# A hybrid encoder block on one core: a shrinking token lead, h of five tiles kept on chip, longer packets for x and the attention's values

## The diff under test

Four things change. The lead of the tokens, which pace adds while the dots stand still at a block's end (at 256 and at 512), was held until the next 128 dots were done and then dropped to zero; it now shrinks in proportion over those 128 dots. The h of tiles 0, 1, 2, 4 and 6 (both tiles of block 0, the first of each later block) is copied by ScalarE from the on-chip h1 to h_cur, and neither stored to DRAM nor loaded from it; the other three tiles are stored singly. The transposed x lies in DRAM so that one partition's part of a block is one run of 8 KB, and not 8 of 1 KB. The attention's values lie in DRAM by head pair and partition: they are read in runs of 1 to 4 KB, where it was 512 bytes, and stored in runs of 512 bytes, where it was 2 KB.

```diff
@@ pace
-        ready = dots[s] - P - LAG + ahead if dots[s] < P * NT else toks[-1] + 4
+        lead = ahead * max(0, P - dots[s] % T) // P
+        ready = dots[s] - P - LAG + lead if dots[s] < P * NT else toks[-1] + 4
@@
+DIRECT = [0, 1] + [TT * b for b in range(1, NB)]
@@ build
-        d_fv = dram("d_fv", SEQ, 512)
+        d_fv = dram("d_fv", 4, P, NT, P)
@@
+        def here(engine, n):
+            if n in DIRECT:
+                engine.wait_ge(s_hd, DIRECT.index(n) + 1)
+            else:
+                engine.wait_ge(s_h[n % 3], 16 * len([m for m in range(n % 3, n + 1, 3) if m not in DIRECT]))
@@ sync
-                sp.dma_start(xTs[b], xT[:, b * T:(b + 1) * T].rearrange("(k p) t -> p k t", p=P)).then_inc(s_xT, 16)
+                sp.dma_start(xTs[b], xT[b]).then_inc(s_xT, 16)
@@ (the same for xTm[b])
-                sp.dma_start(vh[b][:, par, 0:W // P, :], d_fv[0:W, i * P:(i + 1) * P]
-                             .rearrange("(k p) d -> p k d", p=P)).then_inc(s_vh[par], 16)
+                sp.dma_start(vh[b][:, par, 0:W // P, :], d_fv[i, :, 0:W // P, :]).then_inc(s_vh[par], 16)
@@ ln_ of sync
-                if tt == TT - 1:
-                    sp.wait_ge(s_h1, TT * (b + 1))
-                    sp.dma_start(d_h1[b * T:(b + 1) * T, :].rearrange("(t p) d -> p t d", p=P), h1).then_inc(s_h1st, 16)
+                n = TT * b + tt
+                if n not in DIRECT:
+                    sp.wait_ge(s_h1, n + 1)
+                    sp.dma_start(d_h1[n * P:(n + 1) * P, :], h1[:, tt, :]).then_inc(s_h1st, 16)
@@ experts of scalar
-                    if s == FETCH[n]:
-                        act.wait_ge(s_h1st, 16 * (n // TT + 1))
+                    if s == FETCH[n] and n not in DIRECT:
+                        act.wait_ge(s_h1st, 16 * (n // TT))
@@ fv of scalar
-                        act.dma_start(d_fv[t0:t0 + P, :], fvs[b][tt]).then_inc(s_fvst, 16)
+                        act.dma_start(d_fv[:, :, TT * b + tt, :].rearrange("i p c -> p i c"),
+                                      fvs[b][tt].rearrange("p (i c) -> p i c", i=4)).then_inc(s_fvst, 16)
@@ ln_ of scalar
                 last.then_inc(s_hTe, 1)
+                n = TT * b + tt
+                if n in DIRECT:
+                    if n >= 3:
+                        act.wait_ge(s_out[n % 3], 16 * (n // 3))
+                    act.wait_ge(s_h1, n + 1)
+                    act.activation(h_cur[:, n % 3, :], h1[:, tt, :], ACT.Copy).then_inc(s_hd, 1)
@@ experts of vector
-                        dve.wait_ge(s_h[n % 3], 16 * (n // 3 + 1))
+                        here(dve, n)
```

More of the change, by code:

```diff
@@ L529, in build @@
         s_yv, s_ys, s_y, s_out, s_h = sem("s_yv"), sem("s_ys"), sem("s_y"), sems("s_out", 3), sems("s_hc", 3)
+        s_hd = sem("s_hd")
         block = ctx.enter_context(nc.Block())
@@ L694, in att @@
                     head(b, 1)
-                    sp.dma_start(xTm[b], xT[:, b * T:(b + 1) * T].rearrange("(k p) t -> p k t", p=P)).then_inc(s_xTm, 16)
+                    sp.dma_start(xTm[b], xT[b]).then_inc(s_xTm, 16)
                 if mm == 0 and 0 < i < FH // 2 - 1:
@@ L810, in place_free @@
                     pool.wait_ge(s_hTe, TT * NB)
-                    pool.wait_ge(s_h1st, 16 * NB)
+                    pool.wait_ge(s_h1st, 16 * (NB - 1))
                 if BEFORE[p] in U_AT:
@@ L877, in experts @@
                         if n == t and s == UNITS.index(("nrm", b, 0)) + 1:
-                            act.wait_ge(s_h[n % 3], 16 * (n // 3 + 1))
+                            here(act, n)
                             for k in range(2):
@@ L935, in conv_on_pe @@
                 if c:
-                    if c == 9:
-                        act.wait_ge(s_h1st, 16 * b)
+                    if c == 9 and b > 1:
+                        act.wait_ge(s_h1st, 16 * (b - 1))
                     act.wait_ge(s_cv, ci)
@@ L973, in fv @@
                     for tt in range(TT):
-                        t0 = b * T + tt * P
                         act.wait_ge(s_natev[tt], 4 * b + 2)
-                        act.dma_start(d_fv[t0:t0 + P, :], fvs[b][tt]).then_inc(s_fvst, 16)
+                        act.dma_start(d_fv[:, :, TT * b + tt, :].rearrange("i p c -> p i c"),
+                                      fvs[b][tt].rearrange("p (i c) -> p i c", i=4)).then_inc(s_fvst, 16)
             def nrm(b, i):
@@ L1995 @@
         "x": np.asarray(x)[0],
-        "xT": np.ascontiguousarray(np.asarray(x)[0].T),
+        "xT": np.ascontiguousarray(np.asarray(x)[0].T.reshape(KB, P, NB, T).transpose(2, 1, 0, 3)),
         "w_qkv": blocks(w[:, 0:o[3]], 128),
```

## The program it belongs to

```python
proj = h @ w_in                       # q/k/v/z/a/b of DeltaNet, q/k/v/f of attention, two gates
mix = sigmoid(gate_a) * y_a + sigmoid(gate_b) * y_b
h = layernorm(ALPHA * h + mix @ w_o)  # 1024 tokens x 1024
# PEER, per token:
expert, gate = top16_of(product_keys(h @ wq))          # 8 heads x 16 = 128 experts
u = take(u_tab, expert); act = gelu(u . h) * gate      # the "dots"
y = sum_k act[k] * v_tab[expert[k]]                    # the "tokens"
out = layernorm(ALPHA * h + y)
```

## Where the time went without the edit

| | |
|---|---|
| time, median of 3 runs | 3536.77 us (3535.06 to 3541.84) |
| the profiled execution's own time | 3528.73 us |
| its span | 3527.0 us |
| moved by DMA | 1286.72 MB, 365 GB/s over the span |
| of it the gathers (queue q0) | 1073.87 MB |
| busy: PE, VectorE, GpSimd, ScalarE | 2472.7, 2094.6, 2185.1, 659.1 us |

### Its profile

The page is one execution under the profiler, slowest core; times in us unless marked ns, Lnnn a source line. Parts: engine busy times, 40 slices in busy tenths (PEclk is TensorE's granted clock), DMA queues, the critical chain, the costliest instruction groups (busy, mean ns, idle before and its releaser), DMA issues.

```text
span 3527.0 us, 37434 instructions
## 1 busy us (share of the span) xinstructions
PE 2472.7 (70%) x12248; PEld 1532.0 (43%) x12248; DVE 2094.6 (59%) x4939; ACT 659.1 (19%) x1663; POOL 2185.1 (62%) x2093
## 2 busy tenths in 40 slices
PE   8889994678987877677878976777987720233354
PEld 6676872445745554444635644533644400000010
DVE  5133899885568776744448776655456579644400
ACT  3331421332013213321003313321001000000000
POOL 1000577677657766577656767677767667777774
PEclk9999996887988999777988998777998865566688
DMA  4223899899999999899999999999999999999998
GB/s 172 90 90 138 329 409 377 335 398 397 416 389 387 409 410 410 281 387 369 415 410 376 409 411 410 383 372 381 411 412 410 409 410 409 410 409 410 409 410 325
DMA packets 358422, 1286.72 MB, mean 365 GB/s; under 512 B 38610, under 2 KB 58682, under 8 KB 353104
## 3 DMA queue, kind: packets, MB, share of 16 engines
q0 software_dynamic: 294912, 1073.87, 77.4%
q1 hardware_dynamic: 57556, 197.87, 14.8%
q10 hardware_dynamic: 5760, 12.59, 0.9%
HBM read 1271.53 MB, written 12.65 MB: 364 GB/s over the span
## 4 chain that ended last, share of the span: by engine, by line
DMA 25%; PE 24%; DVE 15%; POOL 15%; issue 15%; ACT 3%; DVEq 3%; ACTq 0%; POOLq 0%; SPq 0%
DMA ring<-in_ev,idxT 13%; DVE ring L1284 8%; PE banks L1596 8%; POOL ring L824 7%; POOL ring L838 7%; DMA arena<-in_ev,idxT 5%; DMA ring<-in_eu,eidx 5%; PE banks L1585 5%; PE banks L1606 4%; PE banks L1886 2%; POOL arena L838 1%; DMA arena<-in_eu,eidx 1%; PE banks L1647 1%; PE banks L1798 1%; PE banks L1728 1%
## 5 line engine op out<-in xcount | busy, mean ns | idle before, releaser
L824 POOL DMA_INDIRECT ring<-in_eu,eidx x948 | 1033.7, 1090 | 850.0 <-DVE eidx L1555 381.2
L838 POOL DMA_INDIRECT ring<-in_ev,idxT x902 | 954.2, 1058 | 374.3 <-issue 254.0
L1585 PE MATMUL banks<-ring,wide 128*32 128x512 f32 x3608 | 619.0, 775 | 480.1 <-DMA ring<-in_ev,idxT 418.5
L1284 DVE CUSTOM_DVE_ANT_0 ring<-ring,h_cur 128x1024 f32<-128x1024 f32 x650 | 764.3, 1221 | 139.6 <-DMA ring<-in_eu,eidx 138.0
L1596 PE MATMUL banks<-arena,wslot 128*128 128x256 f32 (+2 forms) x3280 | 744.1, 385 | 23.1 <-DMA wslot<-in_w_pq 10.1
L1596 PEld LDWEIGHTS banks<-arena,wslot 128*128 128x128 f32 (+1 forms) x3280 | 620.5, 193 | 176.0 <-issue 66.8
L1585 PEld LDWEIGHTS banks<-ring,wide 128*32 128x32 f32 x3608 | 119.9, 129 | 807.0 <-DMA ring<-in_ev,idxT 414.1
L1284 DVE CUSTOM_DVE_ANT_0 ring<-ring,banks 128x1024 f32<-128x1024 f32 x298 | 357.4, 1218 | 125.4 <-DMA ring<-in_eu,eidx 116.6
L1606 PE MATMUL banks<-arena 128*128 128x128 f32 x1408 | 212.4, 308 | 43.1 <-ACT arena L1015 27.5
L1606 PEld LDWEIGHTS banks<-arena 128*128 128x128 f32 x1408 | 198.9, 219 | 79.6 <-ACT arena L1015 34.8
L1585 PE MATMUL banks<-arena,wide 128*32 128x512 f32 x488 | 128.2, 877 | 102.9 <-DMA ring<-in_ev,idxT 52.0
(11 more groups left out here) (305 smaller groups left out, 2764.7 us busy)
## 6 DMA issues: line engine op xcount, KB each, us to landing
wslot<-in_w_pq SPq DMA_DIRECT2D x64, 576.0 KB, 8.4
wslot<-in_w_mix SPq DMA_DIRECT2D x24, 1536.0 KB, 10.3
wslot<-in_w_qkv SPq DMA_DIRECT2D x48, 512.0 KB, 6.7
wslot<-in_w_fqk SPq DMA_DIRECT2D x32, 512.0 KB, 7.2
ring<-in_eu,eidx POOLq DMA_INDIRECT x948, 15.2
ring<-in_ev,idxT POOLq DMA_INDIRECT x902, 16.6
wslot<-in_w_out SPq DMA_DIRECT2D x7, 2048.0 KB, 10.4
wslot<-in_w_z SPq DMA_DIRECT2D x16, 512.0 KB, 6.7
```

The source lines that it names most:

```text
L824: pool.indirect_dma_start(out=place(UPOS[k]), out_offset=None, in_=eu, in_offset=bass.IndirectOffsetOnAxis(ap=eidx[:, n % (2 * TT), c // T ...
L838: pool.indirect_dma_start(out=place(VPOS[k]), out_offset=None, in_=ev, in_offset=bass.IndirectOffsetOnAxis(ap=idxT[:, n % (2 * TT), t:t + ...
L1284: dve.tensor_tensor_reduce(out=row, in0=row, in1=hp[0] if held else h_cur[:, n % 3, :] if n < NT - TT else hp[n % 2], scale=1.0, scalar=0. ...
L1585: last = pe.matmul(BY[k][32 * j:32 * j + 32, :], wide32[:, at:at + 32], place(VPOS[4 * q + j])[:, k * 512:(k + 1) * 512], start=(m == 0), ...
```

## A guess before measuring

From the first expert selection on, the DMA engines were taken to bound the kernel. Terms of 14, 9, 8 and 8 us sum to 39, of which 36 were taken for overlap: 3501 us, 3475 to 3527 in 8 of 10 cases.

## Timing with the edit

Change in run time: -0.76%.

| | before | after |
|---|---|---|
| median, first comparison | 3539.31 us | 3511.47 us |
| ratio | | 0.9924 (0.9909 to 0.9938) |
| second comparison (other runs of both) | 3534.34 us | 3514.54 us, 0.9948 (0.9934 to 0.9961) |
| third comparison | 3534.55 us | 3512.51 us, 0.9934 (0.9920 to 0.9949) |
| the profiled execution's own time, span | 3528.73, 3527.0 us | 3514.96, 3513.2 us |

The change is faster, by 0.5 to 0.8%: 27.8 us by the medians of the first comparison, 19.8 and 22.0 by those of the two others. The two profiled executions shown here differ by 13.8 us, half of the first of these, so their traces are read for where time moves and the runs for how much.

The account below looks back on a forecast made before the run.

Parts of the forecast that it names:

- h on chip: Five tiles' h no longer stored and loaded: 9 us for the bytes and 8 us before VectorE's first dot.
- The hole in the gathers of v: At 1400 to 1450 us, 2 gathers start against 17; windows lose 17 and 10 us, half counted as gain, 14 us.
- the bytes: Five tiles' h, stored and loaded, is 5.2 MB, 13 us at 408 GB/s, of which 9 us were counted.
- the first dot: VectorE waited 16.5 us for a load of h before its first dot; half comes through, 8 us.
- The packets: Longer packets of x and values read, less shorter ones of values stored, bring an estimated 8 us over three blocks.
- Full engines at 381 GB/s at 1550 us: At 1550 us, share 1.02 with 381 GB/s was read as short packets, a loss of 3.3 us in 50.
- The rival in the forecast: Fewer finished tokens at later table waits open another 267 GB/s stretch, ScalarE waiting: near 3550 us; chance of slower 0.06.

## Looking back

### Why the prediction was right, and where its sum was wrong

The prediction was 3501 us, 36 us less than before, in a range of 3475 to 3527. The change measured 3511.47 us and ratios of 0.9924, 0.9948 and 0.9934, 20 to 28 us less. The direction and the range held. **The main cause is the shrinking lead, with the longer packets beside it: the lead alone measured 0.9974 (9 us), and the whole change without the lead 0.9981 (6.7 us), so the lead is worth 9 us by itself and 13 to 21 us on top of the rest; the lead and the packets without h on chip took 3512.53 us, where the whole change beside it took 3512.51 us (0.9948 and 0.9934, intervals that overlap).** Keeping h on chip, 17 us of the forecast, is not measurably part of it. That the range held all the same owes something to its width, 10 to 62 us less than before: of the 39 us that were summed h's 17 all but failed to come, and the other parts brought more together than alone.

**The hole in the gathers of v: right in kind, 14 us forecast, 9 measured.** Before, only 2 gathers of v started at 1400 to 1450 us, at 267 GB/s; with the lead alone it is 17 and 368, and the whole kernel takes 0.9974 of the time. Undoing the lead in the changed kernel brings the hole back, with no gather at all at 279 GB/s. Part of the filling comes from the window ahead: over 1350 to 1500 us the rate rises from 334 to 368 GB/s, an estimated 150 x (368 - 334) / 408 = 12.5 us of full rate. Why the tokens stood still was misread in the main, though. The forecast said that the lead falls to zero in one step. But the program allows no token of a new tile before all 128 dots of that tile, and with the lead held the tokens had simply finished their tile. In the lists that the function pace lays down they stand at 256 for 13 units of work: the first 10 by this rule, and only the last 3 because the lead is gone. The timeline of the kernel before shows the last gather of tile 1 and the first of tile 2:

```profile
1401.03 0.95 POOL L838 DMA_INDIRECT ring<-in_ev,idxT  x1 [0.30 <-issue]
1456.59 0.94 POOL L838 DMA_INDIRECT ring<-in_ev,idxT  x1 [0.30 <-issue]
```

The first of these ends the first 256 tokens, and 56 us pass until tile 2 is open. The shrinking lead arrives there later and so does not stop. All ten profiled executions agree: without the new lead the pause between these two gathers of v is 52.8 to 55.6 us, with it no pause near there is over 8.5 us. The lead removes no byte: it puts up to 20 tokens off, by the program's own order of work, and lets them fill the hole. That is why its gain looks large on the way and is partly returned. Against before the kernel after is 22.0 us ahead at 1447.04 us (its load of block 2's first values, 1469.06 before) and 12.8 us at 1544.77.

**In block 3 the same edit shows no gain; that it costs is not shown either.** With the lead alone block 2 takes 15.6 us less and block 3 takes 7.3 us more, by the stores of h at the block ends. The other traces do not repeat the loss: block 3 takes 821.9 to 834.0 us in the four kernels without the new lead and 825.1 to 830.4 us in the six executions with it. What they do repeat is the sum of the two blocks, 1618.7 to 1625.2 us without and 1610.1 to 1617.0 us with it, 9 us apart in the mean, which is the gain that the runs measured for the lead alone. In block 3 the tokens paused too, for 32 to 34 us in the four, and no longer do; but there was no idle capacity to fill: before, at 2250 to 2300 us, only 8 gathers of v started, and the DMA share was still 1.03. Nor would tokens put off there have been easy to make up, as GpSimd was full in the stretch behind it. The windows of the kernel before, of all engines (PE, PEld, DVE, ACT and POOL busy, each with its instructions; PEclk, DMA share, GB/s):

```profile
2250.00:2300.00 50.00, 34.72 (x126) 23.10 (x125) 34.61 (x60) 21.21 (x44) 32.38 (x29) 0.58 1.03 377
2300.00:2350.00 50.00, 38.53 (x187) 20.62 (x190) 27.01 (x45) 10.72 (x28) 40.23 (x33) 0.70 1.03 385
```

At 2300 us POOL is busy for 40.23 us in 33 gathers; with the 0.30 us between two gathers, which the timeline above shows, that is 40.23 + 33 x 0.30 = 50.1 of 50 us. GpSimd starts gathers back to back there and cannot start more. No run isolates GpSimd's part in the time. The forecast counted the DMA engines alone.

**h on chip: 9 us for the bytes and 8 for the first dot forecast, 3.5 measured alone (0.9990, 0.9976 to 1.0004), nothing on top of the lead (0.9975 against 0.9974).** Two steps failed. First, the bytes were priced at the full rate of a saturated stretch, 408 GB/s, as if every byte less were time less. The store at 1010 us does run beside full engines, but what it frees there only lets waiting gathers finish sooner: the next dots wait for the selection of experts, and at 1040 to 1060 us the DMA engines had room already. The two windows before and after:

```profile
1010.00:1020.00 10.00, 3.67 (x14) 3.00 (x15) 6.34 (x12) 1.28 (x3) 8.09 (x7) 0.62 1.02 401
...
1040.00:1060.00 20.00, 16.60 (x94) 9.23 (x95) 17.02 (x48) 8.89 (x18) 10.08 (x10) 0.91 0.90 326
```

```profile
1010.00:1020.00 10.00, 4.76 (x15) 3.81 (x16) 6.13 (x12) 1.88 (x4) 8.17 (x7) 0.50 1.03 414
...
1040.00:1060.00 20.00, 16.89 (x95) 9.47 (x96) 17.02 (x48) 8.83 (x18) 10.15 (x10) 0.91 0.82 301
```

In the first the share is full in both, 1.02 and 1.03. In the second it falls from 0.90 to 0.82, and VectorE is as busy as before with the selection, 17.02 of 20 us: here the freed capacity stands idle. At the last block end it need not, as the page's slices show 409 GB/s or more from there to the last but one, and the one tile's 1.05 MB no longer stored and loaded are an estimated 2.6 us. The traces agree: from block 3's store of h to the end it takes 892.4 to 892.7 us in the four kernels that load all of h and 887.2 to 891.9 us in the six executions with h on chip. So h may bring some 3 us; the timed runs cannot tell that from nothing. Second, the wait of 16.5 us before a reader of h was taken for VectorE's before its first dot, and the row was headed so. A view of a tile lists the idle time of every engine that touches the tile. VectorE's timeline of the kernel before shows the first dot right behind the selection, without a wait:

```profile
398.07 0.17 DVE L1555 SCALAR_TENSOR_TENSOR eidx<-h_cur 128x16 uint32<-128x16 f32 x1
398.19 1.23 DVE L1284 CUSTOM_DVE_ANT_0 ring<-ring,h_cur 128x1024 f32<-128x1024 f32 x1
```

The wait was ScalarE's, for the last tile's h, which is not among the five; ScalarE's timelines, before and after:

```profile
2875.17 1.12 ACT L886 ACTIVATE banks<-h_cur 128x512 f32<-128x512 f32 x2 [16.47 <-DMA h_cur<-d_h]
```

```profile
2861.05 1.12 ACT L898 ACTIVATE banks<-h_cur 128x512 f32<-128x512 f32 x2 [16.26 <-DMA h_cur<-d_h]
```

The load that was in fact removed from the first dot had been asked for at 374 us, and the first dot started at 398.19 us before and 397.92 after.

**The packets: 8 us forecast, 3 measured alone (0.9991, 0.9981 to 1.0000), and 9.8 us between the lead with h and the whole change on one chip.** Alone they bring less than forecast, beside the lead about as much; the reason given is in doubt. Full engines at 381 GB/s at 1550 us were put down to short packets. But with the packets alone changed the two queues of plain transfers take 14.7% and 1.0% of the engines against 14.8% and 0.9%, the same; and in that window the kernel with h alone on chip, its packets as short as before, moved 395 GB/s, while three executions of the whole change moved 384 to 397. What did change is when the transfers land: 1 MB of x in 12.7 us for 21.7 and 512 KB of values in 10.0 for 19.3, but 256 KB of values stored, now in shorter pieces, in 16.1 for 10.3. The Trainium skill, in "DMA: Bandwidth & Descriptors", under "Queues, rings and completion order", says that each DMA engine takes turns between its queues packet by packet, a packet there being a group of descriptors. The landing times agree with that, as a transfer in fewer pieces has fewer gathers between its pieces, but no run here isolates it. Which engine is released by the earlier landing is not shown: neither x nor the values end a long wait in the list of waits, before or after.

**Whether the parts help each other stays open.** The lead (0.9974) times all the rest (0.9981) gives 0.9955; the whole change measured 0.9924, 0.9948 and 0.9934, of which the interval of one holds 0.9955 and those of two do not. The forecast took 3 us off its sum because the gains would overlap; nothing shows that. Measured alone the three parts make 9 + 3.5 + 3 = 15.5 us, and the whole 20 to 28.

The rival in the forecast, another stretch like that of 267 GB/s and ScalarE waiting for a free slot, 3550 us, did not come: the changed kernel's slices from the sixth on stay at 346 GB/s or more, but for the last. Its 3550 us do not follow from its own terms either: 27 us over the time before are 3564 us, and less the 25 us of the other terms 3539 us.

### What to carry to other kernels

A producer that runs ahead under a cap does not gain by arriving early at the cap; spread the lead so that it runs out where the next piece opens, and look at each such place by itself: of the two pauses that were closed here, only in the one with idle DMA engines was there time to win. Before saved bytes are priced at the full rate, look whether the engines run dry soon behind them: what moves just ahead of a stage that waits for a decision is nearly free already. Judge a stretch by all the traces at hand, since two executions of one kernel differ by several microseconds in a block. Before a wait is counted, find in the timeline which engine waited and when.

### What the runs showed that was not expected

GpSimd's start of an indirect gather of 512 KB is not much cheaper than the transfer. At 1400 us in the kernel before a gather takes 0.94 us and the next begins 0.30 us later, which allows 0.524 MB / 1.24 us = 423 GB/s, just over the 410 that the DMA engines moved. In stretches with delta rule, attention and both kinds of gather a gather takes longer (40.23 us for 33, 1.22 us each in the mean at 2300 us: many still 0.94, some 1.98; what makes these long is not shown), so that 33 to 37 in 50 us is all that is started, and DMA engines and GpSimd are both full at 368 to 389 GB/s from 2300 to 2500 us, where quieter stretches reach 410.
